# GpSimd's state operations on 256 elements of a partition at a time in place of 512 and 1024

**Trace summary.** The page is one execution under the profiler, slowest core; times in us unless marked ns, Lnnn a source line. Parts: engine busy times, 40 slices in busy tenths (PEclk is TensorE's granted clock), DMA queues, the critical chain, the costliest instruction groups (busy, mean ns, idle before and its releaser), DMA issues.

```text
span 1676.3 us, 25594 instructions
## 1 busy us (share of the span) xinstructions
PE 1607.9 (96%) x9168; PEld 1318.7 (79%) x9168; DVE 757.6 (45%) x1440; ACT 331.4 (20%) x902; POOL 212.0 (13%) x265
## 2 busy tenths in 40 slices
PE   6999999999999899999999999999899889999998
PEld 4888885867877778888878888767688767788887
DVE  4444211768569534442134441137665884344411
ACT  1000001344666100000000000014347550000000
POOL 2000000232444000000000000003314440000000
PEclk9999999999999899999999999999999999999999
DMA  8877552422466268784487765433217352877651
GB/s 295 280 250 257 139 144 101 143 65 83 143 163 173 75 225 277 251 273 131 121 284 256 246 219 154 144 103 123 82 34 244 103 173 83 271 262 244 211 155 61
DMA packets 234789, 295.14 MB, mean 176 GB/s; under 512 B 10216, under 2 KB 215320, under 8 KB 230968
## 3 DMA queue, kind: packets, MB, share of 16 engines
q1 hardware_dynamic: 224480, 196.32, 39.0%
q0 software_dynamic: 8608, 95.79, 16.6%
q10 hardware_dynamic: 1592, 1.61, 0.3%
HBM read 287.43 MB, written 73.33 MB: 215 GB/s over the span
## 4 chain that ended last, share of the span: by engine, by line
PE 85%; DVE 6%; DVEq 2%; ACT 2%; DMA 2%; issue 1%; SPq 1%; ACTq 1%
PE bank L1842 38%; PE bank L1859 19%; PE bank L1882 7%; PE bank L2246 4%; PE bank L2306 4%; PE bank L1812 3%; PE bank L1889 3%; PE bank L1878 1%; PE bank L2037 1%; SPq L426 1%; DMA h_T<-in_cache_swa_k 1%; DVE decs L1534 1%; DMA cst<-in_constants 1%; PE bank L2099 1%; ACT TM L1031 1%
## 5 line engine op out<-in xcount | busy, mean ns | idle before, releaser
L1842 PE MATMUL bank<-h_T,ring 128*128 128x264 f32 x2816 | 632.7, 388 | 8.9 <-DVE h_T L1137 8.9
L1842 PEld LDWEIGHTS bank<-h_T,ring 128*128 128x128 f32 x2816 | 538.5, 191 | 103.4 <-DVE h_T L1137 10.9
L1859 PE MATMUL bank<-act_T,ring 128*128 128x264 f32 x1408 | 313.9, 386 | 0.0
L1859 PEld LDWEIGHTS bank<-act_T,ring 128*128 128x128 f32 x1408 | 267.6, 190 | 45.7
L1144 DVE TENSOR_SCALAR sg<-sg 128x264 f32<-128x264 f32 x88 | 26.2, 298 | 346.7 <-ACT sg L710 346.7
L1146 DVE RECIPROCAL sg<-sg 128x264 f32<-128x264 f32 x88 | 158.6, 1803 | 6.5
L1882 PE MATMUL bank<-ring,h_T 128*128 128x256 f32 (+2 forms) x512 | 152.0, 451 | 3.2 <-DVE h_T L1137 3.2
L710 ACT ACTIVATE sg<-bank 128x264 f32<-128x264 f32 x88 | 34.4, 391 | 602.9 <-PE bank L1842 602.9
L1882 PEld LDWEIGHTS bank<-ring,h_T 128*128 128x128 f32 x512 | 95.4, 190 | 49.7 <-issue 37.0
L2246 PE MATMUL bank<-wuk,TM 128*128 128x260 f32 x512 | 133.3, 405 | 0.3 <-ACT decs L1039 0.3
L1157 DVE SCALAR_TENSOR_TENSOR x_T<-bank,x_T 128x264 f32<-128x264 f32 x32 | 13.8, 432 | 259.4 <-PE bank L1859 259.4
(11 more groups left out here) (427 smaller groups left out, 1478.6 us busy)
## 6 DMA issues: line engine op xcount, KB each, us to landing
ring<-in_w_gate SPq DMA_DIRECT2D x44, 1024.0 KB, 7.9
ring<-in_w_up SPq DMA_DIRECT2D x44, 1024.0 KB, 10.2
ring<-in_w_down SPq DMA_DIRECT2D x64, 704.0 KB, 6.6
out_s_swa_k<-in_cache_swa_k POOLq DMA_DIRECT2D x16, 2047.0 KB, 9.9
out_s_swa_v<-in_cache_swa_v POOLq DMA_DIRECT2D x16, 2047.0 KB, 15.0
ring<-in_w_in SPq DMA_DIRECT2D x16, 1024.0 KB, 6.5
ring<-in_w_in SPq DMA_DIRECT2D x16, 512.0 KB, 4.5
ring<-in_w_out SPq DMA_DIRECT2D x8, 1024.0 KB, 6.8
```

Of the source, the lines that this page charges most:

```text
L1842: last = pe.matmul(bank(2 * q + g, P, NT), w[:, g, c, q * P:(q + 1) * P], h_T[:, c, :], start=(c == 0), stop=(c == KC - 1))
L1859: last = pe.matmul(bank(4 + m % 2, P, NT), w[:, c, :], act_T[:, c, :], start=(c == 0), stop=(c == FT - 1))
```

**Starting point.**

- median of the runs: 1678.17 us (1670.84 to 5331.74, 3 runs)
- the profiled execution: its own time, its span: 1678.07 us, 1676.3 us
- TensorE matmul busy: 1607.9 us (96%)
- VectorE busy: 757.6 us (45%)
- ScalarE busy: 331.4 us (20%)
- GpSimd busy: 212.0 us (13%)
- chain of waits: TensorE, VectorE, ScalarE, DMA: 85%, 6%, 2%, 2%
- granted TensorE clock, mean: 0.988

**Computes.**

```python
# mLSTM, one token: C is 64 x 64 for each sample and head, n is 64
C_new = dec[..., None, None] * C + jnp.einsum('nhs,nshd,nshe->nhde', wend, kc, vc)
n_new = dec[..., None] * n + jnp.einsum('nhs,nshd->nhd', wend, kc)
num = q @ C_new      # in the form the kernel uses; den = q . n_new
# HGRN2, one token: S is 128 x 64 for each sample and head
S_new = jnp.exp(BL)[..., None] * S + jnp.einsum('nshk,nshv->nhkv', kc * jnp.exp(BL[:, None] - B), vc)
o = q @ S_new
```

**Change tried.** The four slices of 8 rows become eight of 4 rows (256 elements). The operations on STC, which worked on all 1024 elements, are cut into four pieces. Order, semaphores and drains stay as they are.

```diff
-QUARTERS = [slice(8 * j, 8 * j + 8) for j in range(4)]
+PIECES = [slice(4 * j, 4 * j + 4) for j in range(8)]
...
-                for r in QUARTERS:
-                    pool.tensor_tensor(OUTER[:, r], rep(kd[:, r], 2, HD), rep(SI[:, X_DI:X_DI + HD], 1, 8), MUL)
+                for r in PIECES:
+                    pool.tensor_tensor(OUTER[:, r], rep(kd[:, r], 2, HD), rep(SI[:, X_DI:X_DI + HD], 1, 4), MUL)
                     pool.tensor_tensor(STD[:, r], STD[:, r], rep(fd[:, r], 2, HD), MUL)
...
-                for r in QUARTERS:
+                for r in PIECES:
                     pool.tensor_tensor(STD[:, r], STD[:, r], OUTER[:, r], ADD)
                 pool.drain()
-                for r in QUARTERS:
+                for r in PIECES:
                     last = pool.tensor_tensor(OUTER[:, r], STD[:, r], rep(qd[:, r], 2, HD), MUL)
...
-                pool.tensor_scalar(cut(actf, 0, 1024), cut(actf, 0, 1024), sst[:, 7:8], None, MUL)
+                for r in PIECES[0:4]:
+                    pool.tensor_scalar(STC[:, r], STC[:, r], sst[:, 7:8], None, MUL)
...
-                O16 = OUTER[:, 0:16, :]
-                pool.tensor_tensor(O16, rep(k, 2, HD), rep(SI[:, X_MV:X_MV + HD], 1, 16), MUL)
+                for r in PIECES[0:4]:
+                    pool.tensor_tensor(OUTER[:, r], rep(k[:, r], 2, HD), rep(SI[:, X_MV:X_MV + HD], 1, 4), MUL)
...
-                pool.tensor_tensor(STC, STC, O16, ADD)
+                for r in PIECES[0:4]:
+                    pool.tensor_tensor(STC[:, r], STC[:, r], OUTER[:, r], ADD)
...
-                pool.tensor_tensor(O16, STC, rep(q, 2, HD), MUL).then_inc(sem("states_updated"), 1)
+                for r in PIECES[0:4]:
+                    last = pool.tensor_tensor(OUTER[:, r], STC[:, r], rep(q[:, r], 2, HD), MUL)
+                last.then_inc(sem("states_updated"), 1)
```

**Predicted.** It took VectorE's waits behind GpSimd pieces to stand in the chain that scores and key loads follow. About 3 us less waiting per layer, 5 to 6 us in two layers, gave 1673 us, range 1664 to 1681.

**Effect.** The kernel now needs 0.79% less time.

The changed kernel takes 1663.65 us (median of 6 runs, 1659.84 to 1664.16), the kernel before beside it 1675.39 us: a ratio of 0.9921, 95% interval 0.9908 to 0.9934. That is 11.7 us between the medians and 13.2 us (11.1 to 15.4) by the ratio. The profiled execution of the changed kernel took 1661.89 us, with a span of 1660.0.

What follows compares the result with a forecast made beforehand.

Steps and rivals of the forecast that it cites:

- the mechanism: Where page keys become scores, a VectorE operation on SBUF alone that meets a GpSimd operation ends just after it.
- the direct term: VectorE waiting behind GpSimd's state pieces: about 3 us goes in each layer, most of it on the path.
- an excess of 7.9 us: First layer's VectorE time over undisturbed durations: 3.4 in the first state's decay, 2.0 in its last products, 2.5 second state.
- what the smaller pieces cost: On GpSimd, a 256-element piece takes 0.61 us, two replace 1.03 by 1.22; its stretch grows about a fifth, costing nothing.
- The slower outcome that it named: Pieces alternate with VectorE at about 0.9 us; first state late for its sum, waits grow 3 us per layer, about 1684.
- 5 to 6 us in two layers: The whole expected gain, from about 3 us less VectorE waiting per layer, most of it on the path.

**Why the prediction was wrong.**

The prediction was 1673 us with a range from 1664 to 1681; measured were 1663.65, just below the range and 11.7 us under the kernel before, where 5 to 6 had been forecast. The direction and the mechanism held; the sum stopped one step too early.

**The main cause.** A VectorE operation with two SBUF inputs that meets a GpSimd operation waits for its end, and smaller pieces leave a shorter wait: a 4-element operation went from 0.93 to 0.50 us, a 768-element product from 2.75 to 1.15. That takes 3.0 us out of each layer (55.8 to 52.8 us from the start of the first state's update to VectorE's sum of the second), 6.0 of the 11.7 us. Three runs bear it out. Two kernels that both issued the last key loads early, and differed in the pieces alone, lay 5.45 us apart. With the first state's pieces cut alone, the first sum came as early as with the whole change, and the long wait in the second state stayed at 2.75 us. And with the state arithmetic left out, that product took 0.94.

**Right, in part by luck: the size of the direct term.** The prediction put it at about 3 us per layer, most of it on the path, because roughly half of an excess of 7.9 us would go. The path became 3.0 us shorter, and TensorE's two waits for the scores fell from 1.62 and 2.07 us to 0.48 and 1.03 in the first layer (1.62 and 1.10 to 0.61 and 1.56 in the second). But of VectorE's excess only about 2.4 us went there, a third: half in the first state's decay, and nothing in its last products (2.1 us before and after), where the smaller pieces met other operations. Why the path gained more than the excess lost is not shown. The 2.5 us that its sum has for the second state come to 2.2 if only the operations that wait are counted.

**Right: what the smaller pieces cost.** It estimated 0.61 us for a 256-element piece and a GpSimd stretch a fifth longer that costs nothing. The pieces of the first update took 0.61, the two states' stretches on GpSimd grew from 18.7 to 21.9 and from 11.7 to 14.1 us, and the sums that read them still started 3.0 and 7.5 us after GpSimd's end. The slower outcome that it named, pieces of about 0.9 us and a first state too late for its sum, did not come; only the four pieces of the second state's decay, 1.10 us each, and one piece of 1.32 took longer than that in the first layer.

**The step that failed: "5 to 6 us in two layers" as the whole sum.** The prediction said that scores, key buffers and their loads follow VectorE, and then took no time for what follows it. Behind the stretch that the change acts on, VectorE stood 2.19 and 2.26 us in the two layers for the last sample's keys. Those loads were issued behind six others, and GpSimd's state stores, issued at the same time, stretched the six issues from 2.95 to 6.41 and 5.36 us; the keys then took 6.8 and 7.3 us to land, where they took 2.1 with the stores moved away. The change moves both sides apart: counted from the start of the first state's update, the SP queue, which issues the loads, comes to the six 3.2 us earlier in the first layer, with VectorE, and the stores 0.5 us later, with the longer GpSimd work. The wait fell to nothing. Taking this wait away alone, with GpSimd's pieces untouched, was worth 2.5 us (interval 0.7 to 4.4, by 1673.25 us) when the keys were issued first, and 4.4 us (2.2 to 6.4) when the stores were held back.

**What stays open.** 6.0 us direct and 2.5 to 4.4 us for the keys make 8.5 to 10.4 of 11.7 (13.2 by the ratio of the same runs, 11.5 when the change was run again). How these parts divide with TensorE's clock is not settled. The stretch from the last window scores to the first output tile was 17.6 and 17.7 us in the profile before, 12.8 to 16.2 in four layers of the change, and it was longer where 1.2 GHz was granted. The clock also fell in the stretch where GpSimd updates the first state: in three of six layers profiled with 512-element pieces there, after TensorE had stood 2.07 to 2.26 us for VectorE, and in none of eight with 256. And each run has its mean granted clock on record: 0.9896 on average over 36 runs of the kernel before, 0.9929 over 12 of the change. Among the runs of the kernel before, one with a clock higher by 0.001 was about 1.2 us shorter. So the clock goes with an estimated 4 us of the difference, and at equal clock the two kernels lie an estimated 7 us apart. Shorter waits and a higher clock come together here, and no run took the clock by itself. The time of before that the forecast was taken from was a little high, too: 1678.17 us where later runs had 1673 to 1675.

**What to carry to other kernels.**

Where GpSimd and VectorE work on SBUF together, look in VectorE's timeline for short operations that became as long as GpSimd's pieces, and cut the pieces. Do not count on half of the excess: here a third of it went, as smaller pieces also met operations that had been free. Then follow the time that is freed to the next wait: here it also pulled a load out from behind another engine's stores, which was worth 2.5 to 4.4 us by itself. More freed time is not always more gain: with GpSimd's state work left out the kernel was slower (1666.89 us) than with it in small pieces (1661.70), and VectorE stood 4.5 and 5.3 us for keys there.

**What the runs showed of the hardware.**

- Issuing one of these loads from the SP queue took 0.33 us as a rule, and 0.76 to 1.38 us beside GpSimd's stores; six issues took 6.41 and 5.36 us beside them, 2.95 and 3.90 us with the stores moved away. It is not the stores' issuing alone: with the state work left out the six took 4.03 and 4.90 us, 3 us after GpSimd had issued its last store.
- Three key loads of 128 KB landed a median 6.8 and 7.3 us after issue beside the stores, 3.9 and 4.1 us after the change, and 2.1 us with the stores held back.
- GpSimd waits for VectorE as well: its 16-element product took 0.94 us in the kernel before, right where VectorE's 768-element product ran, and 0.28 after the change. One of the 256-element pieces, beside another such product, took 1.32 us where the others took 0.61.
- After waits of TensorE of up to 1.2 us the granted clock fell in one layer and not in the other of one execution of the same instructions (0.83 and 1.00 over 20 us), and the other way round in the next execution that was profiled.
